# Every second weight piece of the second half issued by GpSimd's queue

**Trace summary.** How to read it: one execution, slowest core, us unless ns; L and a number is a source line. 1 busy time by engine, 2 the same in 40 slices (tenths; PEclk the granted TensorE clock), 3 DMA queues, 4 the chain that set the end, 5 groups by cost and what they waited for, 6 DMA issues and landing times.

```text
span 559.8 us, 7332 instructions; the slowest of 8 cores (557.2 to 559.8 us)
## 1 busy us (share of the span) xinstructions
PE 454.8 (81%) x3092; PEld 251.5 (45%) x3092; DVE 113.3 (20%) x231; ACT 102.0 (18%) x188; POOL 33.0 (6%) x51
## 2 busy tenths in 40 slices
PE   0999999999999999999998756666676766566666
PEld 0999677868877758444333211212122222112122
DVE  1851843567253000220000000000000000000001
ACT  2851632443423212111000000000000000000001
POOL 1373000100010000010000000000000000000000
PEclk9999999999999999999999999999999999999999
DMA  8999999999999999999999999999999999999996
GB/s 231 323 344 338 340 331 337 332 345 338 342 333 332 330 346 341 336 338 340 333 339 332 338 336 338 341 341 341 334 344 341 343 342 341 335 338 337 328 334 205
DMA packets 26562, 185.56 MB, mean 331 GB/s; under 512 B 3105, under 2 KB 3618, under 8 KB 4258
## 3 DMA queue, kind: packets, MB, share of 16 engines
q1 hardware_dynamic: 26304, 185.03, 97.7%
q10 hardware_dynamic: 226, 0.07, 0.1%
HBM read 184.83 MB, written 0.26 MB: 331 GB/s over the span
## 4 chain that ended last, share of the span: by engine, by line
DMA 98%; SPq 0%; PE 0%; issue 0%; DVE 0%
DMA raw_x<-weights 27%; DMA raw_late<-weights 23%; DMA raw<-weights 22%; DMA raw_b<-weights 15%; DMA area_a<-weights 8%; DMA raw_own<-weights 3%; PE bank L862 0%; SPq L457 0%; SPq L513 0%; DVE mix L1590 0%
## 5 line engine op out<-in xcount | busy, mean ns | idle before, releaser
L871 PE MATMUL bank<-raw_late,area_c 128*64 128x512 f32 x272 | 65.3, 600 | 26.8 <-DMA raw_late<-weights 26.8
L1569 DVE COPY area_e<-bank 128x512 f32<-128x512 f32 x11 | 7.6, 692 | 261.2 <-PE bank L871 261.2
L871 PE MATMUL bank<-raw_x,area_c 128*64 128x512 f32 x200 | 48.3, 601 | 14.6 <-DMA raw_x<-weights 14.6
L871 PE MATMUL bank<-raw,area_c 128*64 128x512 f32 x160 | 38.4, 601 | 17.7 <-DMA raw<-weights 17.6
L814 ACT ACTIVATE area_e<-bank 128x512 f32<-128x512 f32 x11 | 6.6, 597 | 244.6 <-PE bank L871 244.6
L871 PEld LDWEIGHTS bank<-raw_late,area_c 128*64 128x64 f32 x272 | 18.2, 136 | 68.3 <-issue 42.3
L871 PE MATMUL bank<-raw_b,area_c 128*64 128x512 f32 x120 | 29.4, 601 | 14.8 <-DMA raw_b<-weights 14.8
L871 PEld LDWEIGHTS bank<-raw_x,area_c 128*64 128x64 f32 x200 | 12.9, 136 | 42.9 <-issue 23.0
L836 PE MATMUL bank<-u_store,w_split 128*128 128x256 f32 x64 | 19.1, 299 | 13.5 <-DVE w_split L1288 13.5
L871 PEld LDWEIGHTS bank<-raw,area_c 128*64 128x64 f32 x160 | 10.4, 136 | 42.5 <-issue 25.5
L836 PE MATMUL bank<-w_split,u_store 128*128 128x512 f32 x64 | 26.3, 410 | 0.0
(11 more groups left out here) (263 smaller groups left out, 639.7 us busy)
## 6 DMA issues: line engine op xcount, KB each, us to landing
raw_x<-weights SPq DMA_DIRECT2D x45, 1024.0 KB, 9.4
raw<-weights SPq DMA_DIRECT2D x40, 1024.0 KB, 9.4
raw_late<-weights SPq DMA_DIRECT2D x39, 1024.0 KB, 9.3
raw_b<-weights SPq DMA_DIRECT2D x27, 1024.0 KB, 9.3
area_a<-weights SPq DMA_DIRECT2D x14, 1024.0 KB, 9.2
raw_own<-weights SPq DMA_DIRECT2D x6, 1024.0 KB, 9.4
raw_x<-xw SPq DMA_DIRECT2D x2, 1024.0 KB, 12.0
area_c<-weights SPq DMA_DIRECT2D x1, 1024.0 KB, 8.9
```

Of the source, the lines that this page charges most:

```text
L871: mm = pe.matmul(ps[T * k:T * k + T, :], tile(k), w[:, k, :], start=start and T * k >= added, stop=stop, skip_group_check=added > 0)
L1569: dve.tensor_copy(up_sb, bank[ffn_bank(g, 1)][:, :]).then_inc(up_copied, 1)
```

**Old kernel.**

- time, median of 2 runs: 563.26 us (563.07 to 563.46)
- time of the profiled execution: 561.54 us
- its span, slowest core: 559.8 us (cores: 557.2 to 559.8 us)
- TensorE matmuls busy: 454.8 us (81%)
- VectorE, ScalarE, GpSimd busy: 113.3, 102.0, 33.0 us
- moved by DMA: 185.56 MB, mean 331 GB/s
- the weights' queue, share of 16 engines' span: 97.7%

**Task.**

```python
u = rms_norm(h, norm1_w)
proj = u @ w_in          # mLSTM q, k, v, o, gates; attention q, k, v
hm = mlstm_chunkwise(...) ; ha = dilated attention (three patterns, combined)
h = h + concat(hm, ha) @ w_out
u2 = rms_norm(h, norm2_w)
ff = silu(u2 @ w_gate) * (u2 @ w_up)
h = h + ff @ w_down
```

**Modification.** Odd pieces from 91 to 171 (41 pieces) are issued by GpSimd's queue, after its last other work; SyncE skips them. GpSimd's pieces signal twelve semaphores of their own, taken in turn; the others signal the slot's semaphore as before. The pacing (piece p - 3 has landed) and the wait for the slot's last user are the same on both queues. TensorE waits on whichever semaphore the piece signals.

```diff
+POOL_FROM = 91
+POOL_SEMS = 12
...
+def pool_issues(p):
+
+    return POOL_FROM <= p < N_PIECES - 2 and p % 2 == 1
...
-    LANDING.append(SLOT.count(_slot))
+    LANDING.append(sum(not pool_issues(_q) for _q in range(_p + 1) if SLOT[_q] == _slot))
...
+        pool_landed = [sem(f"pool_landed{i}") for i in range(POOL_SEMS)]
...
+        def landed(engine, p):
+
+            if pool_issues(p):
+                engine.wait_ge(pool_landed[(p - POOL_FROM) // 2 % POOL_SEMS], 16 * ((p - POOL_FROM) // 2 // POOL_SEMS + 1))
+            else:
+                engine.wait_ge(piece_landed[SLOT[p]], 16 * LANDING[p])
+
+        def paced(queue, p):
+
+            landed(queue, p - PACED_BY)
...
             for p in range(N_PIECES):
+                if pool_issues(p):
+                    continue
                 if p >= PACED_FROM:
-
-                    sp.wait_ge(piece_landed[SLOT[p - PACED_BY]], 16 * LANDING[p - PACED_BY])
+                    paced(sp, p)
...
             root(r2, h_mean, 1, h_root)
+            for p in range(N_PIECES):
+                if pool_issues(p):
+                    paced(pool, p)
+                    pool.wait_ge(chunk_used, CHUNK * BEFORE[p] + CHUNK)
+                    pool.dma_start(piece_at(SLOT[p]), weights[p, :, 0:PIECE * COLS]).then_inc(pool_landed[(p - POOL_FROM) // 2 % POOL_SEMS], 16)
...
-                        pe.wait_ge(piece_landed[SLOT[c // 2]], 16 * LANDING[c // 2])
+                        landed(pe, c // 2)
```

**Forecast.** The prediction took weight transfers to bound the kernel: 185 MB at the same rate, 0 us, plus perhaps 1 us for alternating packets or late GpSimd issues, on 563.3 us, giving 564 us, range 559 to 572 us.

**Outcome.** Slower: a run takes 1.4% more time than it did.

| | before | after |
|---|---|---|
| time, median | 563.06 us (561.54 to 576.72, 10 runs) | 574.86 us (567.29 to 599.07, 11 runs) |
| ratio after to before | | 1.0143, 95% interval 1.0104 to 1.0183 |
| profiled execution | 561.54 us | 570.9 us |
| spans of its eight cores | 557.2 to 559.8 us, mean 558.7 | 559.2 to 569.2 us, mean 563.2 |

The ratio counts only executions in which no die's cores were held back together (both kernels have such executions, and the medians include them); the counted ones took 561.54 to 563.90 us before and 567.29 to 574.86 us after. So the cost of the change is read from the ratio: 0.0143 x 563.06 = 8.1 us slower, about 571 us.

What follows compares the result with a forecast made beforehand.

Steps and rivals of the forecast that it cites:

- What bounds the kernel: Whole kernel: weight transfers bind it; the chain that ended last is 98% DMA, DMA share 1.00 from 400 to 450 us.
- GpSimd is free in time and fast enough: Second half: GpSimd's last operation ends at 255.4 us, its first piece issues at about 284 us, with 6.2 us per piece.
- Two queues in turn cost 0 us, perhaps 1 us where their packets alternate: From piece 91 on: three pieces in flight always give engines packets; 185 MB at the same rate, 0 us, perhaps 1 us.
- The slower rival: Last 276 us: GpSimd's packets served less well, rate from 338 to 323 GB/s, 576 us; slower by over 2%: chance 0.10.
- The faster rival: Last 276 us: two queues close packet gaps, hold 346 GB/s, gain 6 us, 557 us; called less likely, no chance of its own.

**Why the prediction was right and where it was wrong.**

The forecast was no change that counts: 564 us with a range of 559 to 572, on a sum of 0 to 1 us. The time stayed within 2%, and about 571 us lies in the range, near its top. But the sum missed: the kernel became 1.43% slower (interval 1.04 to 1.83), 8.1 us, clear of the uncertainty and beyond the one microsecond allowed for. That the range held is owed to its width and not to its reasoning. The main cause is that two queues take turns while only three pieces are in flight: with the same pieces on one queue, GpSimd's, the kernel ran at 1.0016 times the time before, and with five pieces in flight on the two queues at 1.0043.

**What bounds the kernel: held.** The weight transfers did, before and after. In the changed kernel TensorE still waits for the last group's data, and its end is as long as before. Last line of TensorE's timeline on core 3, before:

```profile
554.84 1.95 PE L862 MATMUL bank<-raw_late,area_c 128*64 128x256 f32 x16 [0.25 <-DMA raw_late<-weights]
```

and after:

```profile
564.04 1.95 PE L889 MATMUL bank<-raw_late,area_c 128*64 128x256 f32 x16 [0.29 <-DMA raw_late<-weights]
```

From there to the end of the span are 5.0 us before (559.8 - 554.8) and 5.2 us after (569.2 - 564.0). So the 9.4 us between the two spans lie in the landings, and the lower granted clock (0.88 on this core from 300 to 530 us, 1.00 before) costs nothing at the end: it follows the gaps in the data. One stretch of the changed kernel's core 3 shows it:

```profile
412.05 1.94 PE L898 MATMUL bank<-raw_x,area_c 128*64 128x512 f32 x8 [1.08 <-DMA raw_x<-weights]
417.84 3.46 PE L898 MATMUL bank<-raw_late,area_c 128*64 128x512 f32 x8 [3.86 <-DMA raw_late<-weights]
```

After 3.86 us of waiting the same eight matmuls take 3.46 us where they took 1.94 us at a granted clock of 1.00 (2.4 GHz): for nearly all of them the clock is at the lower of its two levels in this trace, 0.50 (1.2 GHz).

**GpSimd is free in time and fast enough: held.** It takes 0.53 us to put up a piece, and with all pieces from 91 to 171 on its queue the kernel ran at 1.0016 times the time before (0.9989 to 1.0042).

**Two queues in turn cost 0 us, perhaps 1 us where their packets alternate: this step failed.** The prediction said that two queues take turns and neighbours land closer together, and allowed 1 us for it, because with three pieces in flight the engines would always find packets in one queue or the other. The term measured 8.1 us. The premise held on most cores and failed at moments on the worst one: on core 3 landings came at 412.0, 417.7 and 418.8 us, and at 419.0 us 8 of the 16 engines had no packet. But where it held the rate fell too: four of the eight cores kept their engines as busy as before (0.995 or more) and moved 333 to 335 GB/s in place of 338 or 339, because the mean 8 KB packet took 389 to 390 ns in place of 384 to 386. Over eight cores idle engines are 0.4% and longer packets 1.7% of a rate that fell by 2.0%.

The runs isolate the condition for the loss. One queue is as fast as before, also when it is GpSimd's (ratio 1.0016, interval 0.9989 to 1.0042). SyncE's and ScalarE's queues in turn, without GpSimd's, are as slow or slower (1.0195, interval 1.0147 to 1.0244), so it is not GpSimd. With GpSimd's pieces in blocks of nine neighbours the irregular landings sit where the queues meet. Four or five pieces in flight on the two queues keep the bunches (the spread of the gaps between landings is 2.3 and 1.8 us, 1.03 us with three) and every core moves 339 GB/s or more, against 323 to 335 with three; with five the ratio is 1.0043 in place of 1.0143. Four in flight on one queue change nothing (1.0011). So both are needed for the loss, two queues that meet and only three pieces in flight. The changed kernel itself was not run again beside the kernels with four and five in flight; on the chip where four were tried, SyncE's and ScalarE's queues in turn with three in flight had 318 to 337 GB/s.

The Trainium skill, DMA: Bandwidth & Descriptors, section Queues, rings and completion order, says that each engine goes round-robin between the queues that have work for it, a packet at a time. The trace agrees in that both queues are served at once: with four pieces in flight on two queues the packet records of core 3 show the 16 engines split between the two as 8+8, 9+7, 6+9, 8+9 and 6+10 at successive half microseconds (410.0 to 412.0 us; where two packets meet, 17 are counted). How long one engine stays with one queue these counts do not tell. The same page, section SWDGE vs HWDGE vs iDMA, under Issuing engines are not separate DMA queues, holds that starting DMAs on several engines saves only sequencer time; here there was none to save, as SyncE only waited for landings, and no gain was measured.

**The slower rival: its reason fell.** It priced GpSimd's packets as served less well, 323 GB/s over the whole stretch on every core, 576 us. One core of eight did fall to 323 GB/s, and its execution took 570.9 us. But the reason was refuted by the runs with all pieces on GpSimd's queue and with none, and seven cores lost less: the mean span grew by 4.5 us (558.7 to 563.2), the slowest by 9.4 us. Half of the cost is this spread between cores, which a sum made for one core did not contain.

**The faster rival fell.** It had two queues close the gaps between packets and hold 346 GB/s, for 557 us. No core moved more than 335 GB/s from 300 to 530 us.

**Still open.** Why the slow packets get slower when two queues meet with only three pieces in flight was not shown, and they are the larger part of the loss (on core 3 the mean went from 384 to 397 ns; with four in flight it was 380 ns, in a later run). More pieces in flight bring back the busy share and the packets' time alike. Nor is it shown what the 0.4% is that five in flight leave.

**What to carry to other kernels.**

A pacing that counts pieces in flight is tuned for one queue. Spread over a second queue, the same pieces are served side by side and land in bunches, and the reserve left at a landing can sink lower: on core 3 the lowest was 71 unfinished packets in place of 132, and the time grew by 1.43%. Where one queue already keeps the engines at a share of 0.99 or more and its issuer only waits for landings, a second one had nothing to gain here. If two are needed, allow more pieces in flight and look at the gaps between landings, not at the median time from issue to landing, which was 9.3 us on core 3 in both kernels.

**What the runs showed of the hardware that was not expected.**

GpSimd's queue streamed 85 MB in 1 MB pieces at SyncE's rate, with 0.53 us of GpSimd for each and about 8.9 us from issue to landing (9.3 us in the kernel before, in the first runs). It issued 0.28 to 0.41 us after the landing that it waited for, SyncE 0.02 us after. Four in flight across two queues settled by themselves into pairs on six of the eight cores: about every second gap between landings was under 1.5 us and the others over 4.5 us, with no loss of rate.
